# One decoder layer on 8 cores: the halo in a pass of its own, the two-tile group moved from first to last

**Trace summary.** One profiled execution on the slowest core, in us unless ns is written; L12 is line 12 of the kernel. 1 busy time (PEld: TensorE's weight loads), 2 busy tenths in 40 slices (PEclk: granted clock), 3 DMA queues, 4 the chain that ended last, 5 costly groups with the idle time before them and its releaser, 6 DMA issues.

```text
span 943.9 us, 17266 instructions; the slowest of 8 cores (939.4 to 943.9 us)
## 1 busy us (share of the span) xinstructions
PE 804.8 (85%) x5134; PEld 473.0 (50%) x5134; DVE 437.8 (46%) x883; ACT 406.2 (43%) x848; POOL 397.5 (42%) x464
## 2 busy tenths in 40 slices
PE   0747655993888999989999999799999999999975
PEld 0424323671456665545556455465545665666633
DVE  2856945567512537333537652538643340251032
ACT  2253434424442651556461556352456442243132
POOL 3163543326344750438650538532438225130265
PEclk9956867896899999999999999899999999999998
DMA  7998997999578774246853247562544755546492
GB/s 216 176 209 182 197 112 216 164 214 232 162 176 271 251 251 155 90 150 218 258 193 129 93 175 240 171 217 97 144 164 165 245 215 184 219 179 232 178 250 101
DMA packets 28184, 176.78 MB, mean 187 GB/s; under 512 B 4512, under 2 KB 5792, under 8 KB 9760
## 3 DMA queue, kind: packets, MB, share of 16 engines
q1 hardware_dynamic: 20368, 138.84, 42.8%
q0 software_dynamic: 7296, 35.98, 22.2%
q10 hardware_dynamic: 432, 0.86, 0.4%
HBM read 176.00 MB, written 32.90 MB: 221 GB/s over the span
## 4 chain that ended last, share of the span: by engine, by line
PE 70%; DVE 7%; issue 6%; ACT 6%; POOL 5%; DMA 4%; ACTq 0%; POOLq 0%; DVEq 0%; SPq 0%
PE ps L807 24%; PE ps L792 23%; PE ps L772 5%; PE ps L625 4%; PE ps L818 3%; PE ps L598 3%; PE ps L633 3%; POOL accP L588 2%; PE ps L686 2%; DMA xbuf<-xin 1%; DVE h1T L1262 1%; DMA ring<-w_down 1%; DMA ring<-scr_dn 1%; ACT sq L846 1%; PE ps L711 1%
## 5 line engine op out<-in xcount | busy, mean ns | idle before, releaser
L807 PE MATMUL ps<-h1T,ring 128*128 128x384 bf16 (+1 forms) x1536 | 250.0, 320 | 3.5 <-DMA ring<-w_down 2.7
L792 PE MATMUL ps<-rot,ring 128*128 128x384 bf16 (+1 forms) x1440 | 233.9, 325 | 6.4 <-ACT hr L980 5.5
L807 PEld LDWEIGHTS ps<-h1T,ring 128*128 128x128 bf16 x1536 | 148.9, 99 | 103.1 <-issue 19.2
L792 PEld LDWEIGHTS ps<-rot,ring 128*128 128x128 bf16 x1440 | 142.8, 99 | 96.9 <-issue 12.7
L1262 DVE TENSOR_TENSOR h1T<-hr 128x384 bf16<-128x384 bf16 (+1 forms) x192 | 92.5, 492 | 144.6 <-ACT hr L980 144.0
L980 ACT ACTIVATE hr<-ps 128x384 bf16<-128x384 f32 (+1 forms) x192 | 89.4, 473 | 132.2 <-PE ps L792 106.5
L588 POOL TENSOR_TENSOR accP<-accP,sq 128x384 f32<-128x384 f32 (+1 forms) x102 | 101.2, 992 | 80.5 <-ACT sq L846 67.9
L588 POOL TENSOR_TENSOR accB<-accB,sq 128x384 f32<-128x384 f32 (+1 forms) x42 | 41.7, 992 | 145.6 <-ACT sq L846 145.4
L818 PE MATMUL ps<-rot,ring 128*128 128x384 bf16 (+1 forms) x384 | 67.1, 317 | 3.3 <-DVE th L1273 2.2
L772 PE MATMUL ps<-catT,ring 128*128 128x384 bf16 (+1 forms) x352 | 60.4, 327 | 3.5 <-DVE catT L1236 2.0
L1350 POOL TENSOR_TENSOR xbuf<-xbuf,mixb 128x384 f32<-128x384 f32 (+1 forms) x48 | 44.9, 970 | 43.1 <-DVE mixb L1242 43.1
(11 more groups left out here) (157 smaller groups left out, 941.3 us busy)
## 6 DMA issues: line engine op xcount, KB each, us to landing
ring<-scr_dn SPq DMA_DIRECT2D x42, 1024.0 KB, 5.3
ring<-scr_up SPq DMA_DIRECT2D x40, 1024.0 KB, 5.7
ring<-scr_gate SPq DMA_DIRECT2D x12, 1024.0 KB, 5.9
ring<-scr_out SPq DMA_DIRECT2D x9, 1024.0 KB, 5.7
xbuf<-xin SPq DMA_DIRECT2D x5, 1536.0 KB, 12.2
ring<-w_down POOLq DMA_DIRECT2D x6, 1024.0 KB, 15.5
scr_dn<-ring SPq DMA_DIRECT2D x6, 1024.0 KB, 7.3
y<-ff POOLq DMA_DIRECT2D x16, 384.0 KB, 6.1
```

The source lines that it names most:

```text
L792: last = e.matmul(ps[:, mlp_bank((kind, g, i)), 0:M], lhsT=buf[:, k * 512 + (i % 4) * 128:k * 512 + (i % 4) * 128 + 128], rhs=rot_of(g, M) ...
L807: last = e.matmul(ps[:, bank, 0:M], lhsT=buf[:, k * 128:(k + 1) * 128], rhs=h1T[:, k, 0:M], start=(k == 0), stop=(k == 31))
```

**Timings so far.**

- median of 3 runs: 951.14 us (949.44 to 951.96)
- profiled execution: 945.49 us, span 943.9 us (cores 939.4 to 943.9)
- busy in the span: PE 804.8, PEld 473.0, DVE 437.8, ACT 406.2, POOL 397.5 us
- mean granted TensorE clock: 0.939 on the slowest core, 0.935 to 0.942 on all
- matmuls of down and up: 250.0 and 233.9 us busy
- matmuls of gate, out, q and k: 67.1, 60.4 and 52.0 us busy

**Patch.** The halo leaves the groups. The first group is [1, 2, 17], the following ones [3, 4, 5] to [12, 13, 14], the last [15, 16]; so the first has 384 columns in all its work, and the last 256. The sum of columns behind the projections is the same, 2176.

The halo tile gets its own events, all in the first group's time. Its x is loaded by SP right behind the first half of the first group's x. `hs` squares it (ACT, 1024 wide) and sums over the eight channel blocks by halving (DVE), `hm` and `hx` make 1/rms, `hh` scales it to `hH` (eight instructions of 128 on DVE). `hk` projects 16 matmuls of 128 columns to k, `hkr` applies rotary (four products, two sums); `hv` makes u for the last 16 tokens only (32 matmuls of 16 columns) and v (8 of 128); `hve` evicts both on ACT. Scores wait for `hkr`, the first `pv` for the halo's v, the first pooling tree for its u. The rope tables of the first group are four (`tables`).

The halo's buffers lie in parts of `ff`, of the third x buffer and of the second score buffer. The pooling buffers pA and pB grow from 144 to 272 columns and move there too. The last score step of the first group has a score buffer of its own (`PT0`), for that group now has four steps instead of three.

The order table is new. For the places that matter it reads: on ACT `hs` stands between the sixth and seventh square of the first group, `hx` ahead of its `xr`; on DVE `hs` and `hh` stand ahead of `h`, `hkr` behind `kr`; on TensorE `hm` ahead of `xm`, `hk` between `q` and `k`, `hv` between `v` and the scores; on ACT `hve` ahead of the exponentials. Up, down and out of the first three groups interleave nearly as before. In the last groups the order on TensorE is up, down of group 4 with half of the last group's up, then the rest, down, and both gates at the end, as before.

```diff
-GT = [[0, 1, 17], [2, 3, 4], [5, 6, 7], [8, 9, 10], [11, 12, 13], [14, 15, 16]]
+GT = [[1, 2, 17], [3, 4, 5], [6, 7, 8], [9, 10, 11], [12, 13, 14], [15, 16]]
...
-PT_ = [[t for t in g if t not in (HALO, SAMP)] for g in GT]
+PT_ = [[t for t in g if t != SAMP] for g in GT]
...
-    if g == 0:
-        out = [(0, 0, ("next",))]
-    else:
-        out = [(g - 1, GT[g - 1].index(PT_[g - 1][-1]), ("next",))]
+    out = [(g - 1, GT[g - 1].index(PT_[g - 1][-1]) if g else 0, ("next",))]
...
+def tables(g):
+
+    return ([HALO] if g == 0 else []) + GT[g]
...
+    out += [(kind, 0, 1) for kind in ("hs", "hm", "hx", "hh", "hk", "hkr", "hv", "hve")]
...
-    ("tab", 0, 0): (-52.54, 0.0), ("xm", 0, 0): (67.09, 0.0), ("xr", 0, 0): (-184.55, 0.0), ("v", 0, 0): (103.83, 0.0),
...
+    ("tab", 0, 0): (-48.72, 0.0), ("xm", 0, 0): (83.67, 0.0), ("xr", 0, 0): (-118.34, 0.0), ("v", 0, 0): (124.1, 0.0),
...
-    pA = at("pA", [128, 144], F32)
-    pB = at("pB", [128, 144], F32)
+    o_hb = o_ff + 8192
+    pA = at("pA", [128, 272], F32, o_hb)
+    pB = at("pB", [128, 272], F32, o_hb + 1088)
+    hH = at("hH", [128, 8, 128], BF16, o_hb)
+    RXH = at("RXH", [128, 128], F32, o_hb + 2048)
+    cosH = at("cosH", [128, 128], F32, o_hb + 2560)
+    sinH = at("sinH", [128, 128], F32, o_hb + 3072)
+    xH = at("xH", [128, 1024], F32, BASE + 2 * 32 * W + 8192)
+    PT0 = at("PT_x", [128, 4, 2, 2, 128], BF16, BASE + 2 * 32 * W + 8192)
+    sqH = at("sqH", [128, 1024], F32, o_pt + 4096)
...
-    att = [(g, j // 2) for g, j in pieces("qk") if j % 2 == 0]
+    LAST0 = (0, len(steps(0)) - 1)
...
-        return PT[att.index((g, i)) % 3]
+        return PT0 if (g, i) == LAST0 else PT[att.index((g, i)) % 3]
...
-                    lo = C0[g] if kind == "q" else 0
...
-                            last = e.matmul(ps[:, pair + ab, 0:N - lo], lhsT=wi[:, a + ab, k, :],
-                                            rhs=rot_of(g, N)[:, k, lo:N], start=(k == 0), stop=(k == 7))
+                            last = e.matmul(ps[:, pair + ab, 0:N], lhsT=wi[:, a + ab, k, :],
+                                            rhs=rot_of(g, N)[:, k, :], start=(k == 0), stop=(k == 7))
...
+                elif kind == "hm":
+                    e.wait_ge(s_hadd.sem, s_hadd.last)
+                    e.matmul(ps[:, 2, 0:128], lhsT=ones_f[:], rhs=sqH[:, 0:128], start=True,
+                             stop=True).then_inc(s_hm.sem, 1)
+                elif kind == "hk":
+                    for ab in range(2):
+                        e.wait_ge(d_wi[4 + ab].sem, 16)
+                        for k in range(8):
+                            e.wait_ge(s_hh.sem, s_hh.at[k])
+                            last = e.matmul(ps[:, 0, ab * 128:(ab + 1) * 128], lhsT=wi[:, 4 + ab, k, :], rhs=hH[:, k, :],
+                                            start=(k == 0), stop=(k == 7))
+                    last.then_inc(s_hk.sem, 1)
+                elif kind == "hv":
+                    for c in range(4):
+                        e.wait_ge(d_wi[6 + c].sem, 16)
+                        for k in range(8):
+                            e.wait_ge(s_hh.sem, s_hh.at[k])
+                            e.matmul(ps[:, 1, 128 + 16 * c:144 + 16 * c], lhsT=wi[:, 6 + c, k, :], rhs=hH[:, k, 112:128],
+                                     start=(k == 0), stop=(k == 7))
+                    e.wait_ge(d_wi[10].sem, 16)
+                    for k in range(8):
+                        last = e.matmul(ps[:, 1, 0:128], lhsT=hH[:, k, :], rhs=wi[:, 10, k, :], start=(k == 0), stop=(k == 7))
+                    last.then_inc(s_hv.sem, 1)
...
-                    for s in range(3):
+                    for s in range(len(GT[g])):
...
+                        if g == 0:
+                            e.wait_ge(s_hkr.sem, s_hkr.last)
...
+                elif kind == "hs":
+                    e.wait_ge(d_xh.sem, 16)
+                    e.activation(out=sqH[:], in_=xH[:], func=AF.Square).then_inc(s_hsq.sem, 1)
+                elif kind == "hx":
+                    e.wait_ge(s_hm.sem, s_hm.last)
+                    e.activation(out=RXH[:], in_=ps[:, 2, 0:128], func=AF.Ln, scale=1.0 / D,
+                                 bias=eps_t[:, 0:1]).then_inc(s_hx.sem, 1)
+                    e.wait_ge(s_hx.sem, s_hx.at["ln"])
+                    e.activation(out=RXH[:], in_=RXH[:], func=AF.Exp, scale=-0.5).then_inc(s_hx.sem, 1)
+                elif kind == "hve":
+                    e.wait_ge(s_hv.sem, s_hv.last)
+                    e.activation(out=vE[1][:, 0, :], in_=ps[:, 1, 0:128], func=AF.Copy).then_inc(s_hve.sem, 1)
+                    e.activation(out=ubuf[:, :, 0:16], in_=ps[:, 1, 128:192].rearrange("p (c t) -> p c t", t=16),
+                                 func=AF.Copy).then_inc(s_hve.sem, 1)
...
+                elif kind == "hs":
+                    e.wait_ge(s_hsq.sem, s_hsq.last)
+                    for j, n in enumerate((512, 256, 128)):
+                        if j:
+                            e.wait_ge(s_hadd.sem, s_hadd.at[j - 1])
+                        e.tensor_tensor(out=sqH[:, 0:n], in0=sqH[:, 0:n], in1=sqH[:, n:2 * n],
+                                        op=ALU.add).then_inc(s_hadd.sem, 1)
+                elif kind == "hh":
+                    e.wait_ge(d_c["gcol"].sem, 16)
+                    e.wait_ge(s_hx.sem, s_hx.at["exp"])
+                    for k in range(8):
+                        e.scalar_tensor_tensor(out=hH[:, k, :], in0=xH[:, k * 128:(k + 1) * 128], scalar=gcol[:, k:k + 1],
+                                               in1=RXH[:], op0=ALU.mult, op1=ALU.mult).then_inc(s_hh.sem, 1)
+                elif kind == "hkr":
+                    e.wait_ge(s_hk.sem, s_hk.last)
+                    e.wait_ge(s_tab.sem, s_tab.at[0, 0, 3])
+                    for j, (ab, tab) in enumerate(((0, cosH), (1, sinH), (1, cosH), (0, sinH))):
+                        e.tensor_tensor(out=rtH[j], in0=ps[:, 0, ab * 128:(ab + 1) * 128], in1=tab[:],
+                                        op=ALU.mult).then_inc(s_hkr.sem, 1)
+                    for ab in range(2):
+                        e.wait_ge(s_hkr.sem, s_hkr.at[2 * ab + 1])
+                        e.tensor_tensor(out=kT[1][:, ab, 0:128], in0=rtH[2 * ab], in1=rtH[2 * ab + 1],
+                                        op=(ALU.subtract, ALU.add)[ab]).then_inc(s_hkr.sem, 1)
...
-                    U = ubuf[:, i, b0:b0 + size]
+                        if g == 0:
+                            e.wait_ge(s_hve.sem, s_hve.at["u"])
+                        e.wait_ge(s_tab.sem, s_tab.at[g, len(tables(g)) - 1, 3])
+                    U = ubuf[:, i, 0:size]
                     if samp:
                         both_trees(g, i, U, size, wr)
...
             load_x0(e, 0)
+            e.dma_start(out=xH[:], in_=xin[:, XOFF[NG]:XOFF[NG] + 1024]).then_inc(d_xh.sem, 16)
             e.dma_start(out=gcol[:], in_=gcols[:, :]).then_inc(d_c["gcol"].sem, 16)
```

More of the change, by code:

```diff
@@ new lines @@
+    ("gate", 0, 0): (1329.5, 0.35), ("gate", 0, 1): (1404.94, 0.65), ("tn", 0, 0): (1400.17, 0.37),
[5 rows of a table added]
+    ("down", 0, 1): (1219.97, 2.06), ("down", 0, 2): (1237.27, 0.8), ("down", 0, 3): (1243.01, 0.07),
+    ("hs", 0, 0): (-219.35, 0.0), ("hm", 0, 0): (70.76, 0.0), ("hx", 0, 0): (-144.3, 0.0), ("hh", 0, 0): (-183.2, 0.0),
+    ("hk", 0, 0): (109.79, 0.0), ("hkr", 0, 0): (-6.22, 0.0), ("hv", 0, 0): (131.86, 0.0),
+    ("hve", 0, 0): (-38.39, 0.0), ("esk", 0, 0): (6.91, 0.0), ("pwp", 0, 0): (20.14, 0.0),
@@ L189 @@
+    ("cmP", 5, 0): (2804.91, 0.0), ("cpr", 5, 0): (2831.44, 0.0), ("cmA", 5, 0): (2848.89, 0.0),
[14 rows of a table added]
+    ("re", 5, 1): (3335.77, 2.13), ("down", 5, 0): (3396.41, 0.19), ("down", 5, 1): (3406.27, 0.31),
+    ("down", 5, 2): (3409.08, 0.23), ("down", 5, 3): (3417.12, 4.49),
 }
@@ L339, in build_nc @@
     asq = at("asq", [128, 512], F32, o_cs + 4096)
-    pA = at("pA", [128, 144], F32)
-    pB = at("pB", [128, 144], F32)
+    o_hb = o_ff + 8192
[8 more added lines that the diff above has]
+    sqH = at("sqH", [128, 1024], F32, o_pt + 4096)
+    rtH = [sqH[:, 256 + 128 * j:384 + 128 * j] for j in range(4)]
     ubuf = at("ubuf", [128, 4, 16 + W], F32)
@@ L436, in build_nc @@
     s_tabs = signal("tabs", ["sin", "cos"])
-    s_tab = signal("tab", [(g, s, j) for g, _ in pieces("tab") for s in range(3) for j in range(4)])
+    s_tab = signal("tab", [(g, s, j) for g, _ in pieces("tab") for s in range(len(tables(g))) for j in range(4)])
+    s_hsq = signal("halo_sq", ["in"])
+    s_hadd = signal("halo_add", list(range(3)))
+    s_hm = signal("halo_sum", ["in"])
+    s_hx = signal("halo_rstd", ["ln", "exp"])
+    s_hh = signal("halo_h", list(range(8)))
+    s_hk = signal("halo_k", ["in"])
+    s_hkr = signal("halo_rope", list(range(6)))
+    s_hv = signal("halo_vu", ["in"])
+    s_hve = signal("halo_evict", ["v", "u"])
     sq_list = [ev for ev in ORDER if ev[0] in ("xs", "pe", "oe", "m4", "fe")]
@@ L502, in build_nc @@
```

(12 more changed lines are left out.)

147 lines of the change are left out of this document (67 added, 80 removed), and 157 rows, old and new, of the table PLAN.

**Forecast.** Before 300 us a chain of short steps through all engines beside weight casts bounds the kernel, then TensorE's matmuls, then a POOL and DVE tail. 945.5 + 36.5 - 42.4 = 939.6 us, forecast as 945 for the runs' median, range 918 to 962.

**Outcome.** Faster: a run takes 1.1% less time than it did.

The changed kernel takes 939.83 us (median of 4 runs, 937.84 to 941.97); the ratio to the kernel before is 0.989, with a 95% interval of 0.9856 to 0.9923. Its profiled execution took 938.19 us, span 936.6 us. Forecast were 945 us, with 918 to 962 as the range. All ratios here leave out executions in which the cores of one die ran at a lower granted clock than the other die, and a median is given only where no such execution was among them.

A forecast was written before the change was run, and what follows sets the result against it.

The forecast's parts named there:

- the front: Everything before the second group's up blocks, 300 us in the kernel before; claimed to grow by 36.5 us, bounds 11 and 54.
- the rival of the serial front: Before 300 us: the serial front takes all the added work and grows by 54 us, 957 us, scaled 963; chance 0.20.
- Saved behind 300 us: From the second group's up blocks on, without the tail: narrower last-group matmuls, less a dearer first-group gate, save net 34.9 us.
- Tail: Stretch after the last down matmul: narrower last-group gate, POOL adds, last sum, statistics and final add save 7.5 us.
- Up to the first up block: From the start to TensorE's first first-group up block, at 129 us before: claimed to come 21 us later.
- The step of attention: First group's attention, one more step: two rounds of scores, exponential, next scores at 1.96 us each, 3.9 us.
- From the pooling matmuls to the first up block: First group's wider sums, weighted sums, normalization, out, post-norm and products into the up operand: 10.4 us more.
- The longer branch: DVE's pooling trees, parallel to the attention steps, wait for the halo's u and end 11 us later, setting the pooling matmuls.
- 151 to 331 us: First group's up and down blocks, 129 to 235 and 235 to 300 us before: claimed to grow by 6.5 and 9.
- the rival of the clock: Between 129 and 300 us: more work keeps the granted clock at its upper level, 8 us less, 937 us; chance 0.09.
- Hidden by the weights: Behind the pooling matmuls: growth fits into waits for weights, only 11 us stay, 914 us, scaled 920; chance 0.21.
- The last group waits for weights: Last group's up and down: late ring fetches cost 0.8 us for each of 16 blocks, 952.6 us, scaled 958; chance 0.07.

**Why the prediction was right, step by step.**

The time came out within 5 us, but partly by luck: the front grew by 30.6 us instead of 36.5 and 37.9 were saved instead of 42.4, so two errors of about 5 us cancelled, and one part of the change had no term at all.

- *The term that was missing.* The sum took the order table as given. With the old table the front grows by 46.2 us (second group's up blocks at 346.3 instead of 300.1), not 36.5, and 28 us are saved, not 42.4: a slower kernel, as the rival of the serial front had it. (963 forecast there and 964.28 in the profiled execution is a coincidence: that rival had 54 and 42.4.) The new table took 16 us of the front and 10 behind it away again. I had read the old table's waits (the 11.0 us of the earlier trace rows) as idle time into which new work would fall; with the old table the wait was still 10.8 us, so new work does not fall into it by itself, an order has to put it there.
- *Saved behind 300 us:* 34.9 predicted, 32.4 found. Counting columns holds for the busy time: PE's of that stretch fell by 33.1 us (582.8 to 549.7). For the length of the stretch it holds only with the new table; with the old one it fell by 25.3 (600.0 to 574.7), as TensorE's idle time there rose by 5.
- *Tail:* 7.5 predicted, 5.5 found, at a granted clock of 0.90 instead of 0.94.
- *Up to the first up block:* +21 predicted, +21.8 found (128.7 to 150.5), but by other parts. Ahead of the first u it is 3.7, and 2.9 at the end of the values, for 3.6 predicted there (2 for the sums, 1.6 for the rope table). The halo's v and u: 4.6 instead of 2.5; its 16-column matmuls were priced like 128-column ones, and the repeated waits made them dearer. The step of attention: 3.9 predicted; without the halo, but with this step and three tiles, first scores to first pooling matmul is 15.9 us for 11.6, so 4.3. With the halo it is 17.8, another 1.9 without a term: the first score steps run at the lower clock (0.61 for 0.39 us), and two cores have the stop. From the pooling matmuls to the first up block: 10.4 predicted, 8.0 found (80.5 for 72.5).
- *The longer branch.* I had the pooling trees as the longer branch, 11 us late, at the pooling matmuls. They start 13.7 us later, but what the first one waits for is ACT's copy of the values, queued behind the last exponential; the trees are late only for the fourth, by 1.9 us. On the slowest core they start at 54.1 us (51.7 predicted) and end at 73.8, not near 67: they take 19.7 us instead of 15.3. Both branches are about equally long, so that the number came out near was luck, and its reason did not hold.
- *151 to 331 us:* 6.5 and 9 predicted, -5.1 and +13.6 found, 8.5 for 15.5 together. By the rows, busy time rose by 24.7 us (125.2 to 149.9) and idle time fell by 16.2 (45.9 to 29.7); I had idle time fall by 11.7. The granted clock went from 0.82 and 0.92 to 0.91 in both, so part of the rival of the clock is in it: busy time times clock rises by 28 us (108 to 136), busy time by 3.7 less.
- *Hidden by the weights* fell: time taken from the front arrives at the end in full (halo left out, down blocks early). *The last group waits for weights* fell too: behind 331 us the changed kernel's waits name the ring nowhere.

What stays open: which other places of the table make its remaining 20 us, why the instructions come late at the last score matmuls, and how much of the 2.4% is the grouping's own.

**What to carry to other kernels.**

Moving work from a matmul-bound stage into one with idle time paid here only with a new order of the engines' queues: the same regrouping was 1.9% slower with the old order and 1.1% faster with the new one, so the order has to have its own term in the sum. Look for the one in-order instruction that a whole block waits behind (here a statistics matmul, eight post-norm products): putting independent blocks ahead of the first, spreading the second, and the halo's matmuls without their waits brought another 22 us where the change had brought 11. And a wait that has been met still costs, if it stands ahead of each of many short matmuls.

**What the runs showed of the hardware that was not expected.**

- Matmuls of 16 columns take 116 ns each with a met semaphore wait ahead of each, and 25 ns without (32 in 3.71 and in 0.81 us, same place and same operands); the median weight load is 96 ns in both, so without the waits the loads overlap. The Trainium skill, "TensorE: Matmul & The Clock Gate", Part 2, section "Back-to-back issue gap", gives an issue floor of about 25 ns up to 64 columns: the run without waits agrees.
- With 256-column matmuls in TensorE's waits, busy 15.5 of 20 us for 8.2, the granted clock was still 0.59 (0.50 without), and 0.84 in the next 20 us; the front did not move.
- Sequences of 64 score matmuls of 16 columns stopped for 0.4 to 4.4 us, at one matmul in each kernel (its 18th, 34th, 35th or 63rd), on 36 cores of nine kernels. Every stop ended 1.1 to 1.6 us behind the landing of 16 KB in an instruction queue. The rows name no releaser for it ("issue"), so it looks like an engine that waits for nothing.
